# Sub-norm sums one pair of maps earlier, own buffers for the last expert block, and two reordered steps in a two-layer trunk kernel

**Trace summary.** How to read it: one execution, slowest core, us unless ns; L and a number is a source line. 1 busy time by engine, 2 the same in 40 slices (tenths; PEclk the granted TensorE clock), 3 DMA queues, 4 the chain that set the end, 5 groups by cost and what they waited for, 6 DMA issues and landing times.

```text
span 893.2 us, 13503 instructions
## 1 busy us (share of the span) xinstructions
PE 828.3 (93%) x4686; PEld 465.3 (52%) x4686; DVE 317.3 (36%) x855; ACT 263.6 (30%) x616; POOL 58.7 (7%) x65
## 2 busy tenths in 40 slices
PE   4999989899999999997999988998999999999977
PEld 2445864565555555443444477555555555554443
DVE  1554841742222222222222558228322222322222
ACT  3212632322223222222310256123222232222231
POOL 0333000000000000000032310010000000000000
PEclk9999989899999999997999989898999999999979
DMA  9560000999999999999054400039899999999911
GB/s 335 218 216 18 13 1 3 405 352 419 417 418 418 418 418 417 417 414 353 0 195 147 142 12 1 1 122 420 346 417 417 418 418 417 417 418 417 405 67 48
DMA packets 55922, 243.81 MB, mean 273 GB/s; under 512 B 4048, under 2 KB 6736, under 8 KB 39248
## 3 DMA queue, kind: packets, MB, share of 16 engines
q1 hardware_dynamic: 55040, 242.35, 67.9%
q10 hardware_dynamic: 848, 1.03, 0.3%
HBM read 242.31 MB, written 1.05 MB: 272 GB/s over the span
## 4 chain that ended last, share of the span: by engine, by line
PE 73%; DVE 8%; SPq 6%; DMA 6%; issue 4%; ACT 2%; POOL 1%; ACTq 0%; DVEq 0%; POOLq 0%
PE PS L1787 19%; PE PS L1533 12%; PE PS L1819 10%; PE PS L1860 7%; PE PS L1699 6%; PE PS L1831 6%; PE PS L1505 6%; DMA ring<-in_w_up 5%; SPq L574 4%; PE PS L1755 2%; SPq L578 2%; PE PS L1541 1%; PE PS L1548 1%; PE PS L1632 1%; SPq L521 1%
## 5 line engine op out<-in xcount | busy, mean ns | idle before, releaser
L1787 PE MATMUL PS<-ring,aT 128*64 128x256 f32 x1984 | 225.5, 380 | 6.6 <-DMA ring<-in_w_up 6.6
L1787 PEld LDWEIGHTS PS<-ring,aT 128*64 128x64 f32 x1984 | 142.2, 137 | 107.1 <-issue 45.6
L1819 PE MATMUL PS<-ring,ocat 128*64 128x512 f32 x512 | 123.5, 604 | 0.0
L1533 PE MATMUL PS<-ring,aT 128*128 128x512 f32 (+1 forms) x256 | 109.4, 583 | 6.4 <-ACT aT L770 4.0
L1433 DVE TENSOR_TENSOR ocat<-ocat,PS 128x128 f32<-128x128 f32 x64 | 18.4, 288 | 209.6 <-ACT ocat L935 206.2
L1533 PEld LDWEIGHTS PS<-ring,aT 128*128 128x128 f32 x256 | 48.5, 193 | 64.4 <-issue 62.7
L1831 PE MATMUL PS<-pdt,tok 64*128 64x512 f32 x512 | 76.5, 417 | 5.8 <-DVE tok L1445 5.8
L931 ACT ACTIVATE ocat<-PS 128x256 f32<-128x256 f32 x64 | 24.6, 384 | 180.0 <-PE PS L1787 180.0
L925 ACT ACTIVATE pdt<-PS,aT 128x512 fp32r<-128x512 f32 x64 | 44.0, 688 | 110.2 <-PE PS L1819 104.4
L1860 PE MATMUL PS<-ring,aT 128*128 128x512 f32 x128 | 62.0, 645 | 2.6 <-issue 2.6
L1831 PEld LDWEIGHTS PS<-pdt,tok 64*128 64x128 f32 x512 | 43.4, 184 | 36.8 <-issue 23.1
(11 more groups left out here) (252 smaller groups left out, 781.8 us busy)
## 6 DMA issues: line engine op xcount, KB each, us to landing
ring<-in_w_gate SPq DMA_DIRECT2D x64, 1024.0 KB, 15.9
ring<-in_w_up SPq DMA_DIRECT2D x64, 1024.0 KB, 18.0
ring<-in_w_down SPq DMA_DIRECT2D x64, 1024.0 KB, 18.4
ring<-in_w_in SPq DMA_DIRECT2D x6, 2048.0 KB, 13.7
ring<-in_w_out SPq DMA_DIRECT2D x4, 2048.0 KB, 9.3
ring<-in_w_ple_gate SPq DMA_DIRECT2D x4, 2048.0 KB, 20.6
ring<-in_w_in SPq DMA_DIRECT2D x2, 1664.0 KB, 14.6
w_proj<-in_w_ple_proj SPq DMA_DIRECT2D x2, 1024.0 KB, 11.6
```

Of the source, the lines that this page charges most:

```text
L1533: ins = mm(PS[:, b, 0:n], aT[:, k, t * P:(t + 1) * P], w[:, k, :], start=(k == 0), stop=(k == KD - 1))
L1787: ins = mm(PS[half * BLK:(half + 1) * BLK, GU_BANK, 0:FF], xb, w[half][:, k, :], start=(k == 0), stop=(k == KD - 1))
L1819: ins = mm(PS[half * BLK:(half + 1) * BLK, bank_, :], hT[:, r % 2, k, :], w[:, k, half * CB:(half + 1) * CB], start=(k == 0), stop=(k == K ...
```

**Old kernel.**

| what | value |
|---|---|
| time, median of 3 runs | 891.46 us (889.71 to 892.19) |
| profiled execution, its own time | 895.03 us |
| span of the profiled execution | 893.2 us |
| mean granted TensorE clock | 0.969 of full speed |
| PE busy | 828.3 us, 93% |
| DVE busy | 317.3 us, 36% |
| ACT busy | 263.6 us, 30% |
| PE's share of the chain that ended last | 73% |
| DVE's share of that chain | 8% |

**Reference program.**

```python
# differential attention: two softmax maps per head, subtracted, then a norm over each head's 128 values
o = chunk_causal_attention(q, k, v, DIFF_HEAD_DIM ** -0.5)
o = o.reshape(B, DIFF_HEADS, 2, S, DIFF_V_DIM)
o = o[:, :, 0] - lam.astype(o.dtype) * o[:, :, 1]
o = rms_norm(o, subln) * (1.0 - lambda_init)
...
h = h + jnp.concatenate([o_mla, o_diff], axis=-1) @ w_out[i]
m = rms_norm(h, ffn_norm[i])
h = h + hierarchical_moe(m, w_group[i], b_group[i], w_router[i], b_router[i],
                         w_gate[i], w_up[i], w_down[i])      # 4 groups x 8 experts, 2 experts per token
gate = jax.nn.sigmoid((rms_norm(h, ple_norm[i]) @ w_ple_gate[i]).astype(jnp.float32)).astype(h.dtype)
h = h + gate * (p[i] @ w_ple_proj[i])
```

**Modification.** Four edits, each in both layers. (1) `sub_norm` is issued at pair 12 before that pair's two outputs instead of behind them. (2) The last expert block writes its rows to `y_last` and its selection matrix to `G_last`, parts of the `tok` buffer, instead of `y_hl` and `Gb`; the wait for the block before to be combined (`s_prev`) goes, and `last_rows` builds the matrix ahead of the low part. (3) ACT copies the first tile of the gate's turned input between the squares of the first and the second tile, instead of behind all four. (4) PE's waits for the sixth pair of head copies stand ahead of `values(0)` instead of ahead of `turn(0)`.

```diff
--- before.py
+++ after.py
@@ -361,6 +361,8 @@
         pdis = pdt[:, :].rearrange("p (t s) -> p t s", t=TT)
         y_hl = pdt[:, :].rearrange("p (i n) -> p i n", i=2)
         Gb = tok[:, 0, 0:SEQ]
+        y_last = tok[:, 1, 0:2 * CB].rearrange("p (i n) -> p i n", i=2)
+        G_last = tok[:, 0, SEQ:2 * SEQ]
 
         rt = {}
         for name, shape in dict(lg=NG + NE, gmax=1, gc=NG, gi=1, goh=NG, gd=NG, ge=NG, gs=1, pen=NG,
@@ -465,7 +467,6 @@
         s_keysT = stage("keysT", 1)
         s_step = stage("step", 1)
         s_wrow = stage("wrow", 1)
-        s_prev = stage("last_but_one_summed", 1)
         s_disp = stage("disp", KD)
         s_dv = stage("dv", KD // 2)
         s_da = stage("da", KD // 2)
@@ -919,10 +920,10 @@
                     first = block_column(act, j)
                     act.activation(xt[:, buf], mTs[:, :, ds(first, BLK)], ACT.Copy).then_inc(s_x, 1)
 
-                def y_high(it, i, r, bank_=Y_BANK):
+                def y_high(it, i, r, bank_=Y_BANK, rows=y_hl):
 
                     act.wait_ge(s_y, nth(it, r))
-                    act.activation(y_hl[:, 0, :], PS[:, bank_, :], ACT.Copy,
+                    act.activation(rows[:, 0, :], PS[:, bank_, :], ACT.Copy,
                                    scale=wrow[:, ds(i * REGIONS + r, 1)]).then_inc(s_yh, 1)
 
                 def expert(it, i, r, first=False):
@@ -943,13 +944,12 @@
                 with act.Fori(1, rounds_) as i:
                     for r in range(REGIONS):
                         expert(before + i, i, r)
-                act.wait_ge(*s_prev.at(l))
-                y_high(before + rounds_, rounds_, -1, LAST_BANK)
+                y_high(before + rounds_, rounds_, -1, LAST_BANK, y_last)
                 square(l, 2, 0)
                 square(l, 2, 1)
+                evac(l, 3, 0)
                 square(l, 2, 2)
                 square(l, 2, 3)
-                evac(l, 3, 0)
                 evac(l, 3, 1)
 
                 def sigmoid(j):
@@ -1240,12 +1240,12 @@
                     if m + 4 < 16:
                         maximum(m + 4)
                         maximum(m + 5)
+                    if m == MAPS + 4:
+                        sub_norm()
                     if m == MAPS + 6:
                         sub_scale()
                     output(m)
-                    ins = output(m + 1)
-                    if m == MAPS + 4:
-                        sub_norm()
+                    output(m + 1)
                 dve.wait_ge(*s_Oe.at(l))
                 dve.sem_inc(s_oc.sem, 1)
                 for t in range(TT):
@@ -1433,13 +1433,26 @@
                     tt(hT[:, r % 2], sg, PS[:, H_BANK, 0:KF * P].rearrange("p (k s) -> p k s", k=KF)[:, :, BLK:2 * BLK],
                        ALU.mult).then_inc(s_hid, 1)
 
-                def output_rows(it, i, r, bank_=Y_BANK):
+                def last_rows(it, i, r):
+
+                    base = cst[:, ds(i * REGIONS + (C_BASE + r), 1)]
+                    dve.wait_ge(s_G, nth(it, r - 1))
+                    ts(Gp, key[:, 0, :], base, None, ALU.is_equal).then_inc(s_Gp, 1)
+                    dve.wait_ge(s_Gp, nth(it, r))
+                    stt(out=G_last, in0=key[:, 1, :], scalar=base, in1=Gp, op0=ALU.is_equal,
+                        op1=ALU.add).then_inc(s_G, 1)
+                    dve.wait_ge(s_y, nth(it, r))
+                    dve.wait_ge(s_yh, nth(it, r))
+                    stt(out=y_last[:, 1, :], in0=PS[:, LAST_BANK, :], scalar=wrow[:, ds(i * REGIONS + r, 1)],
+                        in1=y_last[:, 0, :].bitcast(F32), op0=ALU.mult, op1=ALU.subtract).then_inc(s_yl, 1)
+
+                def output_rows(it, i, r):
 
                     dve.wait_ge(s_y, nth(it, r))
                     base = cst[:, ds(i * REGIONS + (C_BASE + r), 1)]
                     ts(Gp, key[:, 0, :], base, None, ALU.is_equal).then_inc(s_Gp, 1)
                     dve.wait_ge(s_yh, nth(it, r))
-                    stt(out=y_hl[:, 1, :], in0=PS[:, bank_, :], scalar=wrow[:, ds(i * REGIONS + r, 1)],
+                    stt(out=y_hl[:, 1, :], in0=PS[:, Y_BANK, :], scalar=wrow[:, ds(i * REGIONS + r, 1)],
                         in1=y_hl[:, 0, :].bitcast(F32), op0=ALU.mult, op1=ALU.subtract).then_inc(s_yl, 1)
                     dve.wait_ge(s_Gp, nth(it, r))
                     stt(out=Gb, in0=key[:, 1, :], scalar=base, in1=Gp, op0=ALU.is_equal,
@@ -1453,8 +1466,7 @@
                     for r in range(REGIONS):
                         hidden(before + i, r)
                         output_rows(before + i, i, r - 1)
-                dve.wait_ge(*s_prev.at(l))
-                output_rows(before + rounds_, rounds_, -1, LAST_BANK)
+                last_rows(before + rounds_, rounds_, -1)
                 def add_tokens(j):
 
                     if j % 2 == 0:
@@ -1677,13 +1689,13 @@
                 pe.wait_ge(*s_hTs.at(l, 5))
                 scores(2)
                 for m in range(0, 16, 2):
-                    if m == 0:
-                        pe.wait_ge(*s_hTv.at(l, 6))
-                        pe.wait_ge(*s_hTs.at(l, 6))
                     turn(m)
                     turn(m + 1)
                     if m + 4 < 16:
                         scores(m + 4)
+                    if m == 0:
+                        pe.wait_ge(*s_hTv.at(l, 6))
+                        pe.wait_ge(*s_hTs.at(l, 6))
                     values(m)
                     values(m + 1)
 
@@ -1820,7 +1832,7 @@
                                      w[:, k, half * CB:(half + 1) * CB], start=(k == 0), stop=(k == KF - 1))
                     ins.then_inc(s_y, 1)
 
-                def combine(it, r, start=False, stop=False):
+                def combine(it, r, start=False, stop=False, rows_=y_hl, G=Gb):
 
                     pe.wait_ge(s_yl, nth(it, r))
                     pe.wait_ge(s_G, nth(it, r))
@@ -1828,7 +1840,7 @@
                         for i in range(2):
                             for c in range(2):
                                 rows = slice(c * BLK, (c + 1) * BLK)
-                                ins = mm(bank(2 * t + c), Gb[rows, t * P:(t + 1) * P], y_hl[rows, i, :],
+                                ins = mm(bank(2 * t + c), G[rows, t * P:(t + 1) * P], rows_[rows, i, :],
                                          start=start and i == 0, stop=stop and i == 1)
                         if stop:
                             ins.then_inc(s_cmb.sem, 1)
@@ -1851,8 +1863,8 @@
                         down(before + i, r - 1)
                 end = before + rounds_
                 down(end, -1, LAST_BANK)
-                combine(end, -2).then_inc(s_prev.sem, 1)
-                combine(end, -1, stop=True)
+                combine(end, -2)
+                combine(end, -1, stop=True, rows_=y_last, G=G_last)
                 def gate_part(t, c):
 
                     wg = slots(ITEM[l, f"gate{c}"], KD, CB)
```

**Outcome.** Change in run time: -1.6%.

The changed kernel takes 877.19 us (median of 4, 875.50 to 877.33) against 891.83 us for the kernel before in the same comparison: 14.6 us less, ratio 0.9838 with a 95% interval of 0.9820 to 0.9856. The profiled execution took 875.5 us with a span of 873.7 us at a mean granted clock of 0.988; the one of before had 893.2 us at 0.969. These two traces are 19.5 us apart, more than the medians, because single executions of the kernel before differ by 8 us (886.7 to 894.8 us over 38 others) and its profiled one, 895.03 us at the lowest clock of all, is slower than every one of them. Where time went is read from the traces; how much, from the medians.

The account below looks back on a forecast made before the run. PE, 93% busy, was taken to wait for DVE's serial chains at the ends of maps and experts: 2 x (2.1 + 1.95) = 8.1 us saved gives 883.4, and 1.2 us of clock gives 882.2 us, range 876.0 to 886.5.

Parts of the forecast that it names:

- The sum of squares moved ahead of a pair's outputs: End of the maps: sum of squares starts 2.2 us earlier, right after the copy; counted as 2.1 us a layer.
- Own buffers for the last expert block: End of the experts: DVE need not wait for the block before to be combined, so PE starts 1.95 us earlier a layer.
- The first turn of the maps, no longer held by the wait for the sixth pair of head copies,: Start of the maps' turns: an earlier first turn gains 0, since the second waits for its own exponentials.
- The gate's copy between the squares: Gate's turned input: moving the copy gains 0, since it waits for PE's turns, not for the squares.
- The clock: Half-speed stretches after PE's waits: some get shorter or vanish, about 3 us each; 1.2 us taken in all.
- The way to a slower time: Clock falls into dense products in all four places, costing 12 us against 8.1 saved: 895 us; chance of slower 0.02.

**Why the prediction was right in its sign and range, and far too small in its term for the clock.**

The forecast was 882.2 us in a range of 876.0 to 886.5; the kernel took 877.19 us, inside it but 5 us below the forecast. The gain is 14.6 us where 9.3 were forecast. Its main cause is double. In each layer PE waits less for VectorE at the end of the maps and at the end of the experts, worth about 7 us (8.1 were forecast); and with less idle time on PE the stretches at half clock behind these waits, four in the trace of before, went, worth about 7.7 us more. (The split is an estimate: over 90 executions of eight kernels, a straight line gives 0.59 us of time for each 0.001 of mean granted clock.) The second was shown by a kernel that filled PE's waits with transposes nobody reads and moved the gate's copy, but left the sum of squares and the last block's buffers as they were: its mean granted clock rose from 0.9744 to 0.9894 and its time fell to 885.33 us.

- **The sum of squares moved ahead of a pair's outputs** was put at 2.1 us a layer. In the traces the scaling starts 2.28 us earlier against the squares, in both layers, as the sum starts 0.47 us behind the start of the copy and not at its end. With this edit alone the kernel took 884.39 us, by the estimate 3.6 us less than before at equal clock. Mechanism and size right: the copies, the sum and the root on GpSimd kept their durations (0.55, 1.21 and 1.64 us), so adding them along the chain was enough.
- **Own buffers for the last expert block** were put at 1.95 us a layer. PE's idle time before the last combine went from 2.37 and 2.36 to 0.42 us: 1.95 us. With the buffers alone the kernel took 884.18 us, by the estimate 3.3 us less at equal clock. Right.
- **The first turn of the maps, no longer held by the wait for the sixth pair of head copies,** was put at 0. In layer 2 PE waited 1.20 and 0.42 us ahead of the first two turns, and waits 0.59 and 1.01 us after the change: 1.62 and 1.60 us in all, since the second turn waits for its own exponentials. Right by the trace; it was not timed alone.
- **The gate's copy between the squares** was put at 0, since in the trace of before PE's turns ended at 855.66 us and the squares at 855.63 us. That reading held only at half clock. At full clock the eight turns take 1.16 us instead of 1.98 us, and then the squares end last: with the copy put back PE waits 1.90 us before the gate product instead of 1.28 us, 0.62 us a layer. Wrong, by 1.2 us; small, and not resolved by the time of that run (878.08 us). The longer wait can also cost clock: with the copy put back, layer 1's first sixteen gate matmuls took 8.80 us and not 7.10 us.
- **The clock** was put at 1.2 us in all, at about 3 us for each low stretch, with the remark that stretches might only move. This is the term that was mis-sized: it came out at about 7.7 us. The price was about right behind the experts, where the path from the first residual add to the second turned tile fell by 3.8 and 3.9 us, of which 0.62 us is the copy, so 3.2 to 3.3 us are the clock; behind the maps, where it was 0.9 and 1.5 us, it was two to three times too high. What was wrong was how many would go: I took the four as mostly lasting or moving, and in the trace after none of them is left or has moved. That trace is set against the slowest execution of the kernel before, so four is likely more than the usual: the mean clock rose by 0.013, and by 0.019 between the two traces.
- **The way to a slower time**, the clock falling later into dense products, was given 895 us. It did not come with the change, whose four executions have clocks of 0.986 to 0.988. That the place of a fall can shift is shown: in the kernel with only the sum moved, the profiled execution had layer 1's gate product at 0.55 and layer 2's at 1.00, the fall having come earlier there, and ten executions ran from 880.02 us at 0.986 to 890.44 us at 0.973. None of the ten took longer than the median of the kernel before.

What fell together with the half-speed stretches is the idle time ahead of them. Before the change PE's waits behind the experts were 0.56, 2.36, 0.92 and 1.28 us, with 1.2 to 2.0 us of work between; after it they are 0.55, 0.42, 0.92 and 1.28 us, and the clock stays at 1.00. The Trainium skill, "TensorE: Matmul & The Clock Gate", section "What's actually happening", says that the clock follows how busy the array has recently been; by that rule filling a wait with work for PE should do as well as removing it, and the fillers agree: with 22 transposes a layer in the two waits at the end of the maps, both places stayed at 1.00, and the kernel took 887.90 us. They also show the limit: filling only the wait between the combines, with 1.90 us of waiting left before the gate product, kept a shorter half-speed stretch and took 891.10 us. And less idle time is no guarantee: with all the waits filled and the copy moved, one layer's gate product still fell to 0.63 in the profiled execution.

Open: why the clock falls in one layer or execution and not in another with the same idle time. With a wait of 1.90 us just ahead of it, the gate product ran at 1.00 in both layers of the kernel that had only the new buffers, and lost its clock for a while in layer 1 alone of the changed kernel with the copy put back. The runs show that it varies (0.971 to 0.980 in the kernel before), not what decides it.

**What to carry to other kernels.**

Where TensorE runs at 0.50 just behind a chain of short waits, a cut in such a wait can pay twice, once for the wait and once for the dense product behind it. Price each stretch from the trace, by place, and give its going a real chance rather than a token one. Read ties near such a stretch again for full clock: what ended together at half clock does not at full clock. And compare kernels by time and mean granted clock over several executions, since one trace of each made this gain look like 19.5 us instead of 14.6.

**What the runs showed that was not expected.**

- The clock fell without a long wait: before the change the longest idle time of PE ahead of the half-speed stretch behind the experts was 2.36 us, and behind the maps 1.72 us.
- 38 executions of the same kernel lie between 886.7 and 894.8 us, in step with their mean clock (0.980 down to 0.971). The changed kernel's four lie within 1.9 us.
- Matmuls that compute nothing made the kernel faster: 22 transposes a layer at the end of the maps, ratio 0.9954 (0.9937 to 0.9972). The split puts 1.6 us of cost on them at equal clock, but in the trace PE still waits 0.41 and 0.72 us for VectorE behind them, so they delay nothing there, and most of that cost may be the error of the split.
- Three half-speed stretches remain in the trace after the change, where each layer's experts start (near 170 and 600 us) and at layer 2's first maps (near 522 us). The trace before had all three at the same places, and none of the edits shortens the waits there in sum.
